# Neighbourhood attention with v as the weights and the probabilities streaming, and another order of loads and groups at the start

## The diff under test

Values become the weights (128 keys by 64 channels) and the probabilities stream through them (up to 512 columns); the two heads of a pair write the two halves of the partitions of one PSUM bank. The sums come from a second set of matmuls whose weights are 64 columns of ones (or of the flag), into another bank, so that each sum stands in 64 equal rows. `ne` takes the reciprocal of that whole bank and multiplies into `qO`; the item `nt`, with its transposes and copies, is gone. The buffers of the biased scores change their order, and with it the waits of their first uses. In layer 0 the load of the second slab waits for x's first half, x's second half waits for another slab, and the projections take two column groups and four v tiles of the first half before the second half.

```diff
-    nv = [2, 2, 2, 2, 2, 2, 0, 4] if l else [0, 2, 2, 2, 2, 4, 0, 4]
+    nv = [2, 2, 2, 2, 2, 2, 0, 4] if l else [0, 4, 2, 2, 2, 2, 0, 4]
...
-        blocks = blocks[0:6:2] + blocks[1:6:2] + blocks[6:]
+        blocks[1], blocks[2] = blocks[2], blocks[1]
...
-                if here and (n >= 1 or len(here) > 3):
+                if l == 0 and b == 1:
+                    if n == 3:
+                        groups += [[v] for v in here]
+                elif here and (n >= 1 or len(here) > 3):
...
-    extra = {7: [("nsa", l, 0, c, 1) for c in range(8)]}
-    extra[11] = [("nsq", l, 0, 1, c) for c in range(8)] + [("nrs", l, 0, 1), ("ntw", l, 0, 0, 1)]
+    extra = {5: [("nsa", l, 0, c, 1) for c in range(8)]}
+    extra[7] = [("nsq", l, 0, 1, c) for c in range(8)] + [("nrs", l, 0, 1), ("ntw", l, 0, 0, 1)]
     for c in range(8):
-        here = extra.setdefault(12 + c // 2, [])
+        here = extra.setdefault(8 + c // 2, [])
...
-    extra[18] = [("ones", l)]
+    extra[12] = [("ones", l)]
...
-        stream += [("ns", l, u, k) for k in (0, 2, 1, 3)]
-        if u > 0:
-            stream.append(("nt", l, u - 1))
-        stream.append(("ns", l, u, 4))
+    stream = [("ns", l, u, k) for u in range(16) for k in (0, 2, 1, 3, 4)]
...
+    0: [(0, 0, 512, "c", False)],
+    1: [(0, 0, 512, "c", False)],
+    2: [(0, 0, 256, "g0", True), (256, 256, 256, "g3", True)],
+    3: [(0, 0, 128, "ex", True), (0, 128, 256, "g1", True), (256, 384, 128, "g1", False)],
+    4: [(256, 384, 128, "ex", True), (128, 0, 128, "g2", False), (256, 128, 256, "g2", True)],
...
-        sbias = [b.rearrange("p (h n) -> p h n", h=2) for b in (rsn_osb[:, 0:1024], vst2[:, :], rs2[:, :], xs2[:, :])]
+        sbias = [b.rearrange("p (h n) -> p h n", h=2) for b in (rsn_osb[:, 0:1024], xs2[:, :], rs2[:, :], vst2[:, :])]
...
-                        e.wait_ge(slab_ld[slab_buf["qk", 0, 1]], 16 * slab_load["qk", 0, 1])
+                        e.wait_ge(slab_ld[slab_buf["qk", 0, 0]], 16 * slab_load["qk", 0, 0])
...
+                    if n == 1:
+                        e.wait_ge(x_ld[0], 16)
...
-                    for p in range(2):
+                    for sums in (True, False):
                         if k == 0 and U >= 1:
-                            e.wait_ge(en_on, U)
...
+                            e.wait_ge(en_rz if sums else ot_n, U)
+                        for out0, col, w, blk, every in NA_PARTS[k]:
+                            for p in range(2):
...
+                                if sums:
+                                    V = work[:, 0:64] if every else work[:, 64:128]
+                                rows = slice(64 * p, 64 * p + 64)
+                                dst = ps[rows, 3072 + 512 * sums:3584 + 512 * sums]
+                                src = PT[n % 80 % 6][:, p * 512 + col:p * 512 + col + w]
...
+                                ins = e.matmul(dst, V, src, start=k == 0, stop=k == 4, skip_group_check=True)
...
                     if t % 48 == 1:
+                        e.wait_ge(q_bo, 32 * (l + 1))
+                    if t % 48 == 2:
+                        e.wait_ge(q_fin, 32 * (l + 1))
+                    if t % 48 == 3:
                         e.wait_ge(v_bf, 16 * (l + 1))
+                        e.wait_ge(v_ex, 16 * (l // 2 + 1))
                         e.wait_ge(v_st[0], 16 * 8 * (l + 1))
                         e.wait_ge(v_st[1], 16 * 8 * (l + 1))
...
-                    e.reciprocal(out=rz4, in_=O[:, :, :, 64]).then_inc(en_rz, 1)
-                    e.tensor_tensor(out=twb[U % 2][:, 0:512].rearrange("p (b h e) -> p b h e", b=4, h=2),
-                                    in0=O[:, :, :, 0:64], in1=rz4.unsqueeze(3).to_broadcast([128, 2, 4, 64]),
-                                    op=ALU.mult)._wait_ge(en_rz, U + 1).then_inc(en_on, 1)
...
+                    e.reciprocal(out=tw[0][:], in_=bank(7)).then_inc(en_rz, 1)
+                    e.tensor_tensor(out=qO[:, c, half(h)], in0=bank(6), in1=tw[0][:], op=ALU.mult)                         ._wait_ge(en_rz, U + 1).then_inc(ot_n, 1)
```

More of the change, by code:

```diff
@@ L118, in na_order @@
 def na_order(l):
-    stream = []
-    for u in range(16):
-        stream += [("ns", l, u, k) for k in (0, 2, 1, 3)]
-        if u > 0:
-            stream.append(("nt", l, u - 1))
-        stream.append(("ns", l, u, 4))
+    stream = [("ns", l, u, k) for u in range(16) for k in (0, 2, 1, 3, 4)]
     out = stream[:3]
@@ L127, in na_order @@
     for n, it in enumerate(stream):
+        u, k = it[2:]
         if n + 3 < len(stream):
             out.append(stream[n + 3])
[L130 to L140, removed]
+        if u > 0 and k == 0:
+            held.append(("nv",) + it[1:])
+            continue
+        out += held + [("nv",) + it[1:]]
+        held = []
+        if k == 4:
+            out.append(("ne", l, u))
+            if u + 4 < 16:
+                out.append(("bt", l, u + 4))
+    return [("bt", l, 2), ("bt", l, 3)] + out, []
 def o_order(l, late):
@@ L296, in build_program @@
         for it in order:
-            if it[0] in ("ns", "nt") and it[1] == l:
+            if it[0] == "ns" and it[1] == l:
                 stream_na[it] = sum(1 for k in stream_na if k[1] == l)
@@ L371, in build_program @@
         Vsd = work[:, 8320:18720].rearrange("p (t h e) -> p t h e", t=10, h=8)
-        V1n = work[:, 0:8448].rearrange("p (t h e) -> p t h e", t=8, h=16)
-        Vsn = work[:, 8448:16896].rearrange("p (t h e) -> p t h e", t=8, h=16)
+        V1n = work[:, 128:8320].rearrange("p (t h e) -> p t h e", t=8, h=16)
+        Vsn = work[:, 8320:16512].rearrange("p (t h e) -> p t h e", t=8, h=16)
         kX = work[:, 16896:18944].rearrange("p (h c n) -> p h c n", h=2, c=8)
@@ L439, in build_program @@
                              "ed_on", "ed_tr", "ot_d")]
-        sn_mm, add_n, ex_n, av_n, en_rz, en_on, en_tr, ot_n = [
-            sem(k) for k in ("sn_mm", "add_n", "ex_n", "av_n", "en_rz", "en_on", "en_tr", "ot_n")]
+        sn_mm, add_n, ex_n, av_n, en_rz, ot_n = [
+            sem(k) for k in ("sn_mm", "add_n", "ex_n", "av_n", "en_rz", "ot_n")]
         o_mm, o_dve = sem("o_mm"), sem("o_dve")
@@ L568, in pool_program @@
                                 .then_inc(att_ld, 16)
[L569 to L575, removed]
+                        e.memset(work[:, 0:64], 1.0)
+                        e.tensor_copy(out=work[:, 64:128], in_=flagb[:, 0:64]).then_inc(ones_ok, 1)
                     else:
@@ L796, in pe_program @@
                         old = na_slot[l, R - 3]
-                        if old[0] == "ns" and old[3] < 2:
+                        if old[3] < 2:
                             e.wait_ge(ex_n, nth[old] + 1)
-                        elif old[0] == "ns":
+                        else:
                             e.wait_ge(add_n, 48 * (l // 2) + 3 * old[2] + old[3] - 1)
-                        else:
-                            e.wait_ge(ot_n, nth[old] + 1)
                     ex0 = 64 if h == 0 else 0
@@ L855, in pe_program @@
-                    ins.then_inc(av_n, 1)
[L856 to L871, removed]
+                            e.wait_ge(en_rz if sums else ot_n, U)
@@ new lines, in pe_program @@
+                        for out0, col, w, blk, every in NA_PARTS[k]:
+                            for p in range(2):
+                                head = 2 * c + p
+                                if blk == "c":
+                                    V = Vsn[:, k, head]
+                                elif blk == "ex":
+                                    V = Vsn[:, 2 + h, head]
+                                elif every:
+                                    V = V1n[:, 4 * h + int(blk[1]), head]
+                                else:
+                                    V = Vsn[:, 3 + 2 * h + int(blk[1]), head]
+                                if sums:
[3 more added lines that the diff above has]
+                                src = PT[n % 80 % 6][:, p * 512 + col:p * 512 + col + w]
+                                if blk == "ex":
+                                    ex0 = 64 if h == 0 else 0
+                                    dst = dst[:, out0:out0 + 256].rearrange("p (b n) -> p b n", b=2)[:, :, ex0:ex0 + 64]
+                                    src = src.rearrange("p (b n) -> p b n", b=2)
+                                else:
+                                    dst = dst[:, out0:out0 + w]
+                                ins = e.matmul(dst, V, src, start=k == 0, stop=k == 4, skip_group_check=True)
@@ L877, in pe_program @@
                             e.wait_ge(add_n, 48 * (l // 2 + 1))
-                            e.wait_ge(ot_n, 16 * (l // 2) + 15)
                         else:
@@ L1020, in act_program @@
                             ._wait_ge(add_n, t + 1).then_inc(ex_n, 1)
[L1021 to L1025, removed]
                 elif kind == "f1":
@@ L1183, in dve_program @@
                     if t % 48 == 1:
+                        e.wait_ge(q_bo, 32 * (l + 1))
```

(22 more changed lines are left out.)

## The program it belongs to

```python
s_win = jnp.einsum('brjqhd,brjkhd->bhrjqk', qg, kg) * scale + bias[None]
s_win = jnp.where(mask, s_win, NEG_INF)
s_ctx = jnp.einsum('brjqhd,bkhd->bhrjqk', qg, kc) * scale
p = softmax(concatenate([s_win, s_ctx], axis=-1), axis=-1)
o = einsum('bhrjqk,brjkhd->brjqhd', p[..., :nw], vg) + einsum('bhrjqk,bkhd->brjqhd', p[..., nw:], vc)
```

## Where the time went without the edit

| what | us or share |
|---|---|
| median of 3 runs | 2120.63 (2118.8 to 2251.04) |
| the profiled execution's own time | 2128.62 |
| its span on core 7, the slowest | 2127.1 (other cores from 2105.6) |
| TensorE (PE) busy | 1953.1 (92%) |
| ScalarE (ACT) busy | 1112.4 (52%) |
| VectorE (DVE) busy | 982.9 (46%) |
| chain that ended last | PE 77%, ACT 8%, DVE 5%, DMA 4% |
| the product with v of the neighbourhood layers (L852) | 1408 matmuls of 65 columns |

### Profiler output for the unedited kernel

How to read it: one execution, slowest core, us unless ns; L and a number is a source line. 1 busy time by engine, 2 the same in 40 slices (tenths; PEclk the granted TensorE clock), 3 DMA queues, 4 the chain that set the end, 5 groups by cost and what they waited for, 6 DMA issues and landing times.

```text
span 2127.1 us, 36990 instructions; the slowest of 8 cores (2105.6 to 2127.1 us)
## 1 busy us (share of the span) xinstructions
PE 1953.1 (92%) x13308; PEld 977.9 (46%) x13308; DVE 982.9 (46%) x1509; ACT 1112.4 (52%) x1612; POOL 316.2 (15%) x423
## 2 busy tenths in 40 slices
PE   1879999999998878999998999999999896899999
PEld 0334666444443344444443466644444344544444
DVE  0756455743133367643137845564312336664311
ACT  1757889532026677532027789954302676754300
POOL 1433111000014300000004511100000440000000
PEclk9897889999999967999999999999999997699999
DMA  9576545366436762266444675535743766324451
GB/s 170 137 129 155 118 92 101 60 118 121 78 67 136 161 195 100 60 119 120 79 70 118 157 157 106 106 66 93 129 77 67 135 160 199 115 41 79 73 113 53
DMA packets 62474, 235.40 MB, mean 111 GB/s; under 512 B 18144, under 2 KB 18272, under 8 KB 39776
## 3 DMA queue, kind: packets, MB, share of 16 engines
q0 software_dynamic: 34160, 155.29, 42.1%
q1 hardware_dynamic: 28144, 77.75, 10.4%
HBM read 350.55 MB, written 37.75 MB: 183 GB/s over the span
## 4 chain that ended last, share of the span: by engine, by line
PE 77%; ACT 8%; DVE 5%; DMA 4%; issue 4%; POOL 1%; DVEq 0%; ACTq 0%; SPq 0%; POOLq 0%
PE ps L912 21%; PE ps L898 21%; PE ps L702 9%; PE ps L765 6%; ACT work L997 5%; PE ps L886 5%; PE ps L709 4%; PE ps L852 3%; PE ps L747 3%; DMA nv<-vst 2%; DMA xT_sb<-xT 2%; PE ps L671 1%; PE ps L720 1%; ACT hT L956 1%; ACT work L1019 1%
## 5 line engine op out<-in xcount | busy, mean ns | idle before, releaser
L898 PE MATMUL ps<-hT,slab 128*128 128x512 bf16 x2048 | 446.5, 379 | 2.8 <-ACT hT L956 2.8
L912 PE MATMUL ps<-work,slab 128*128 128x512 bf16 x2048 | 443.2, 379 | 0.0
L997 ACT ACTIVATE work<-ps 128x1024 bf16<-128x1024 f32 x320 | 310.6, 1024 | 30.5 <-PE ps L747 28.9
L912 PEld LDWEIGHTS ps<-work,slab 128*128 128x128 bf16 x2048 | 200.4, 98 | 241.6
L898 PEld LDWEIGHTS ps<-hT,slab 128*128 128x128 bf16 x2048 | 199.3, 98 | 242.7 <-issue 4.6
L702 PE MATMUL ps<-hT,slab 128*128 128x512 bf16 x1024 | 260.4, 395 | 28.6 <-ACT hT L956 27.9
L765 PE MATMUL ps<-work 128*128 128x129 bf16 x2560 | 213.8, 229 | 1.5 <-DVE rsn_osb L1150 0.6
L765 PEld LDWEIGHTS ps<-work 128*128 128x128 bf16 x2560 | 155.2, 101 | 78.9 <-issue 71.9
L1229 DVE SCALAR_TENSOR_TENSOR xT_sb<-ps,modT,xT_sb 128x512 f32<-128x512 f32 x64 | 48.0, 750 | 304.0 <-PE ps L912 304.0
L702 PEld LDWEIGHTS ps<-hT,slab 128*128 128x128 bf16 x1024 | 102.8, 100 | 164.9 <-issue 57.8
L945 ACT ACTIVATE sqs<-xT_sb 128x512 bf16<-128x512 f32 x70 | 44.1, 630 | 256.7 <-DVE xT_sb L1229 225.9
(11 more groups left out here) (132 smaller groups left out, 2198.2 us busy)
## 6 DMA issues: line engine op xcount, KB each, us to landing
slab<-w_fc POOLq DMA_DIRECT2D x64, 1024.0 KB, 8.6
slab<-w_ada POOLq DMA_DIRECT2D x48, 1024.0 KB, 9.1
slab<-w_qk POOLq DMA_DIRECT2D x16, 1024.0 KB, 10.6
nk<-work SPq DMA_DIRECT2D x64, 256.0 KB, 2.5
nv<-vst SPq DMA_DIRECT2D x64, 256.0 KB, 2.8
tabs<-bias SPq DMA_DIRECT2D x16, 1024.0 KB, 6.1
hT<-bias SPq DMA_DIRECT2D x16, 1024.0 KB, 5.1
slab<-w_v POOLq DMA_DIRECT2D x8, 1024.0 KB, 8.8
```

Source lines behind the costliest of these rows:

```text
L898: ins = e.matmul(bank(n % 4), slab(it)[:, kc * 512 + (f % 4) * 128:kc * 512 + (f % 4) * 128 + 128], h3[:, kc, half(hf)], start=kc == 0, st ...
L912: ins = e.matmul(bank(g % 4), slab(it)[:, kc * 128:(kc + 1) * 128], h1T[:, kc, half(hf)], start=kc == 0, stop=kc == 31)
L997: e.activation(out=PT[n % 160 % 6], in_=ps[:, 1024 * (n % 2):1024 * (n % 2) + 1024], func=AF.Exp, scale=0.125)._wait_ge(sd_mm, n + 1).then ...
```

## Measured

Slower: a run takes 3.7% more time than it did.

The changed kernel takes 2197.03 us (median of 4 runs, 2196.08 to 2197.82), the kernel before 2119.72: a ratio of 1.0366, 95% interval 1.0346 to 1.0386, 77 us slower. One of the four runs of the kernel before, 2251.0 us, fell in a slower state of the chip and is left out of the ratio.

A forecast was written before the change was run, and what follows sets the result against it. The prediction took VectorE, with the large reciprocal, to bound each neighbourhood unit. From 2120.6 us it added 58 and took off 13 (8 at the start, 5 for the stores of v): about 2166 us, range 2115 to 2195.

The forecast's parts named there:

- +58 us: Two neighbourhood layers: each of 32 units takes 1.8 us more than the 6.69 us before, +58 us in all.
- The reciprocal's price: VectorE's epilogue: a reciprocal of 512 elements a partition, near 6 ns an element, takes 3.3 to 4.3 us.
- The unit of 8.5 us: Neighbourhood layers: VectorE's 8.15 us, with the last addition, exponential and product still to pass, makes a unit of 8.5 us.
- The bottleneck it named: Neighbourhood layers: VectorE becomes the bottleneck, its unit being 3.66 + 3.8 + 0.69 = 8.15 us.
- x's first half, 8 us back: Start: x's first half no longer shares transfers with all four slabs; of TensorE's 22.41 us wait, 8 us come back.
- The wait for the stores of v, 5 us back: Neighbourhood layers: the second addition's 11.00 us wait moves two additions on, saving some 2.5 us a layer, 5 in all.
- The other side, 2073 us: Neighbourhood layers: reciprocal at 0.69 us, ScalarE bounds the unit at 5.6 us, kernel 2073 us; faster by over 2%: 0.13.

## Looking back

### Why the prediction was right in its direction and too small

The prediction gave 2166 us: +58 us for the two neighbourhood layers, 8 us back at the start and 5 us back from a wait for the stores of v. Measured were 2197.0 us, against 2119.7 for the kernel before.

The main cause of the loss is the reciprocal of 128x512 elements, 3.36 us on VectorE where the product beside it takes 0.69, in a chain that every one of the 32 units has to pass. With an operation of 0.69 us in its place (so without the division by each query's sum) the kernel took 2066.7 us instead of 2197.0. The second cause is that TensorE's clock is low in the work that follows each of these waits. Per unit of layer 1 (for the two kernels as they are, the mean from the first reciprocal to the sixteenth; for the two others a steady unit):

| | us per unit |
|---|---|
| kernel before, clock 0.74 on average | 6.69 |
| new product, cheap operation instead of the reciprocal, clock 1.00 | 5.73 |
| new product, reciprocal, TensorE kept at work in it, clock 1.00 | 8.39 |
| changed kernel, clock 0.91 in the wait and 0.53 in the work | 10.13 |

- **The reciprocal's price.** The prediction estimated 3.3 to 4.3 us, and used 3.8, from a row of 8 elements, whose excess of 49 ns over another operation gave 6 ns an element; it measured 3.36. The low end follows from that row (512 x 6.1 ns and the rest of the small operation); the high end does not. The Trainium skill's page "VectorE: DVE Perf Modes", section "First, the fixed hardware budget", says that the reciprocal is an iterative divide with a repeat count of 8. An estimate of eight cycles an element at that page's 0.96 GHz gives 512 x 8 / 0.96 = 4.27 us; the trace shows less, and the measurement decides.
- **The unit of 8.5 us: this step failed.** The prediction took VectorE to be the bottleneck, with 8.15 us of work a unit, and added 0.35 us for the last addition, its exponential and the last product to pass. That was 1.8 us more than before in each of 32 units, its +58 us. Measured were 10.13 us, 3.44 more. It put TensorE's clock at nothing: TensorE stands in each reciprocal, then works through 6.5 us at a granted clock of 0.53. Filling the wait with repeated scores, added work that changes no result, brought the clock to 1.00 and the unit to 8.39 us, and took the kernel from 2197.0 to 2146.2 us. That 8.39 is so near to 8.5 is in part luck: there VectorE works 7.55 us a unit, 0.6 less than was counted, and waits 0.84 us for the last product, 0.5 more.
- **What the term came to.** Counted in 32 units, as the prediction did, +58 us was 110 us: about 85 of it the reciprocal (2.66 a unit), 56 the clock after it (1.74 a unit), less 31 (0.96 a unit) by which the unit with the cheap operation lies below that of the kernel before. Only 0.4 of this 0.96 is left against the units of the kernel before that ran at a clock of 1.00, 6.14 us on average; the rest goes with the clock. In the trace each layer has fifteen steps from reciprocal to reciprocal, 101 us more in the two layers of core 7; the first unit of each layer ends sooner, 11 us in all, and the layers lose 90.
- **The bottleneck it named.** In the changed kernel VectorE is not full; it waits 2.6 us a unit for TensorE. The chain of a unit is the reciprocal and then TensorE's 6.5 us of work, which may not start before the bank of sums is read. With the accumulators copied out first that wait was gone, and the kernel still took 2189.0 us, as the reciprocal still stood ahead of the next unit's additions; with it moved behind them, 2142.3 us at the same work, with VectorE's own 7.98 us a unit as the floor.
- **x's first half, 8 us back: right by luck.** The prediction expected x's first half to come sooner, with fewer slabs loaded beside it. The start of the change alone, put into the kernel before, measured 2109.9 us against 2118.2, the 8 us that were forecast, but not by the way that was given: the first norm does come 13 us sooner (33.5 us against 46.6 in the changed kernel), but the first projection starts no earlier (55.7 us against 55.4 with the start alone), as it now waits for slabs. Attention in layer 0 starts 6 to 15 us earlier, core by core (173.5 to 177.7 us against 181.7 to 192.5). Which of the reordered groups brings how much of this was not taken apart.
- **The wait for the stores of v, 5 us back.** The prediction had this wait move from the second addition of a layer to the fourth. The second addition no longer waits 11.00 us; the fourth waits 7.50 us in layer 1 and 5.42 in layer 3. From the stage's first matmul to the first reciprocal it is 14.7 us instead of 19.8 in layer 1 and 12.5 instead of 18.6 in layer 3: 11 us, not 5, though the new wait still depends on when the stores land.
- **The other side, 2073 us.** If the reciprocal ran at an ordinary operation's 0.69 us, the prediction said, ScalarE would bound the unit at 5.6 us and the kernel would take 2073 us. With an ordinary operation in its place the unit took 5.73 us and the kernel 2066.7, so the price was about right. ScalarE was busy 86% of ten such units, and part of the gain came with the clock, which the prediction did not count. The condition, a reciprocal of 0.69 us, was false.

### What to carry to other kernels

Before an epilogue is widened (from 8 reciprocals a partition to 512), price the operation by element from a small row of the trace, and then look at who stands while it runs: the chain through an in-order engine counts, not its busy share. If TensorE is what stands, cost its next stretch at the lower clock, and test that by giving it harmless work. A long operation belongs behind the short ones that other engines wait for.

### What the runs showed of the hardware

- The granted clock can run in opposite phase to the work: 0.91 in the 3.4 us in which TensorE stood and 0.53 in the 6.6 us in which it worked, unit after unit (nearly all of the later units took 10.24 us). In the kernel before, units swung between 5.84 us at a clock of 1.00 and 7.51 us at 0.50.
- The reciprocal's time grows with the elements of a partition: 207 ns for 8 and 3357 ns for 512, 6.25 ns an element on average between the two. From a copy in SBUF it takes 3.35 us, the same as from PSUM, where a copy or a product of 128x512 takes 0.69.
- Matmuls into two column groups run side by side. In the run with the cheap division ten of them, two of 512 columns and eight of 256, 3,072 together, took 0.84 us, 0.27 ns a column, where eight full-width projections (4,096 columns) of the same run took 1.89 us, 0.46 ns a column:

```profile
779.65 0.84 PE L856 MATMUL ps<-work 128*64 128x512 bf16 x10 [0.32 <-DVE qO L1187]
```

```profile
64.27 1.89 PE L698 MATMUL ps<-hT,slab 128*128 128x512 bf16 x8
```

The Trainium skill's page "TensorEngine Tiling (Array Packing)", section "Key Properties", says that tiles run loads and matmuls in parallel. The trace agrees: 0.27 against 0.46 ns.
